# Attention scores on two halves of the systolic array, and a substitution ahead of two transfers, in a hybrid attention and delta-rule block

## The edit

`att_scores` makes one product per head, on the 64 rows that hold its queries and keys, where one product on 128 rows made two heads; the products of the upper heads go to bank 1 and of the lower heads to bank 3, 256 columns of each. The copies out of PSUM read both banks. As bank 1 has other users, the scores of the even chunk wait until ScalarE has read the queries' rows out of it (`q_eps`), and L842, which writes to bank 1, waits until the odd scores are copied (`sO`). On GpSimd `back_rows` runs ahead of the two DMAs of `decay_in`. On ScalarE the exponential E moves from slot 12 to slot 26, and the copy into `blk` goes ahead of the other chain step of its slot.

```diff
@@ -593,12 +593,11 @@
             causal(0)
             for p in range(PAIRS):
                 power_of("length", "k_eps", row[:, 1, :], row[:, 4, :], p)
+                back_rows(p)
                 if p + 1 < PAIRS:
                     pool.wait_ge(sem("egb"), p + 1)
                     pool.wait_ge(sem("am"), p + 1)
                     decay_in(p + 1)
-                back_rows(p)
-                if p + 1 < PAIRS:
                     causal(p + 1)
                     unit_blocks(p + 1)
                     power_of("rms", "o_eps", row[:, 8, :], row[:, 9, :], p)
@@ -837,6 +836,7 @@
 
                 pe.wait_ge(sem("y_out"), nth("y_out", 5, p))
                 pe.wait_ge(sem("u_other"), p + 1)
+                pe.wait_ge(sem("sO"), PAIRS) if isinstance(p, int) else pe.wait_ge(sem("sO"), p + 2)
                 pe.wait_ge(sem("q_eps"), p + 1)
                 for x in range(4):
                     mm = pe.matmul(C[0:CH, 1, x * CH:x * CH + CH], Yz[:, 1, x, 0:CH], Um[:, x, CH:P], start=True, stop=True)
@@ -894,17 +894,20 @@
                     tr = pe.transpose(C[:, 3, u * P:u * P + P], qr[:].rearrange("p h d -> p (h d)")[:, u * P:u * P + P], ident[:])
                 tr.then_inc(sem("q_cols"), 1)
 
-            def att_scores(i, n):
+            def att_scores(i, n, chain):
 
                 if n == 0:
                     pe.wait_ge(sem("qTc"), i + 1)
                     pe.wait_ge(sem("kvS"), i + 1)
+                    if chain:
+                        pe.wait_ge(sem("q_eps"), i)
                 else:
                     pe.wait_ge(sem("sE"), i + 1)
                 for j in range(2):
-                    o = C[:, 3, :].rearrange("p (b j c) -> p j b c", b=2, j=2)[:, j]
-                    mm = pe.matmul(o, qT[:, n, 2 * j:2 * j + 2, :].rearrange("p a c -> p (a c)"),
-                                   kS[:, :, CH * n:CH * n + P], start=True, stop=True)
+                    for b in range(2):
+                        R = slice(64 * b, 64 * b + 64)
+                        mm = pe.matmul(C[:, 1 + 2 * b, P * j:P * j + P], qT[R, n, 2 * j:2 * j + 2, :].rearrange(
+                            "p a c -> p (a c)"), kS[R, b, CH * n:CH * n + P], start=True, stop=True)
                 mm.then_inc(sem("scores"), 1)
 
             def att_turn(i, n):
@@ -966,7 +969,7 @@
                 if k == 5:
                     att_q(i, chain)
                 elif k in (6, 8):
-                    att_scores(i, (k - 6) // 2)
+                    att_scores(i, (k - 6) // 2, chain)
                 elif k == 13:
                     att_turn(i, 0)
                 elif k == 14:
@@ -1230,7 +1233,7 @@
 
             def qk_front(k, i):
 
-                if k == 12:
+                if k == 26:
                     act.wait_ge(sem("am"), i + 1)
                     for x in range(4):
                         h, t = x // 2, x % 2
@@ -1312,14 +1315,15 @@
                     if c == 1:
                         r.then_inc(sem("o_sum"), 1)
 
+            def rows_copy(p):
+
+                act.wait_ge(sem("x_prod"), nth("x_prod", 0, p))
+                act.activation(blk[:].rearrange("p x i j -> p (x i j)"), C[:, 0, 0:256], ACT.Copy).then_inc(sem("vu_out"), 1)
+
             def inverse_k(k, p):
 
 
-                if k == 5:
-                    act.wait_ge(sem("x_prod"), nth("x_prod", 0, p))
-                    act.activation(blk[:].rearrange("p x i j -> p (x i j)"), C[:, 0, 0:256],
-                                   ACT.Copy).then_inc(sem("vu_out"), 1)
-                elif k in (9, 11, 13):
+                if k in (9, 11, 13):
                     act.wait_ge(sem("x_prod"), nth("x_prod", (k - 7) // 2, p))
                     act.activation(VU[:].rearrange("p v x c -> p (v x c)"), C[:, 0, 0:384],
                                    ACT.Copy).then_inc(sem("vu_out"), 1)
@@ -1343,7 +1347,8 @@
                                    ACT.Copy).then_inc(sem("qTc"), 1)
                 elif k == 10:
                     act.wait_ge(sem("scores"), 2 * i + 2)
-                    act.activation(flat(sO[:]), C[:, 3, :], ACT.Copy).then_inc(sem("sO"), 1)
+                    act.activation(sO[:].rearrange("p (b j) c -> p b (j c)", b=2), C[:, 1:4:2, 0:256],
+                                   ACT.Copy).then_inc(sem("sO"), 1)
                 elif k in (11, 12):
                     n = k - 11
                     m = (sE, sO)[n]
@@ -1373,6 +1378,8 @@
                 for k in range(32):
                     split(pos, k)
                     if chain:
+                        if copy_at(k) == 5:
+                            rows_copy(i - 1)
                         chain_k(stage_at(k), i - 1)
                     if k in (9, 17, 25):
                         pad_in(i, k // 8 - 1)
@@ -1403,6 +1410,8 @@
                 split(Pos(4 * U_GA + LEAD), n)
                 if n in LAST_AT:
                     chain_k(stage_at(LAST_AT[n]), PAIRS - 1)
+                    if copy_at(LAST_AT[n]) == 5:
+                        rows_copy(PAIRS - 1)
                     inverse_k(copy_at(LAST_AT[n]), PAIRS - 1)
                 if n >= 56:
                     b = n - 56
@@ -1847,9 +1856,10 @@
             def att_k(k, i):
                 if k == 7:
                     dve.wait_ge(sem("scores"), 2 * i + 1)
-                    s = C[:, 3, :].rearrange("p (r c) -> p r c", r=4)
-                    dve.tensor_scalar(sE[:, :, 0:CH], s[:, :, 0:CH], cst[:, ds(C_PREV + i, 1)], None, ALU.add)
-                    dve.tensor_scalar(sE[:, :, CH:], s[:, :, CH:], 1.0, None, ALU.mult).then_inc(sem("sE"), 1)
+                    s = C[:, 1:4:2, 0:256].rearrange("p b (j c) -> p b j c", j=2)
+                    e = sE[:].rearrange("p (b j) c -> p b j c", b=2)
+                    dve.tensor_scalar(e[:, :, :, 0:CH], s[:, :, :, 0:CH], cst[:, ds(C_PREV + i, 1)], None, ALU.add)
+                    dve.tensor_scalar(e[:, :, :, CH:], s[:, :, :, CH:], 1.0, None, ALU.mult).then_inc(sem("sE"), 1)
                 elif k == 9:
                     dve.wait_ge(sem("sE"), i + 1)
                     dve.tensor_reduce(sm[:, 0, 0:4], sE[:], AX.X, ALU.max).then_inc(sem("row_max"), 1)
```

## What the kernel has to compute

```python
# branch A: 32 query heads of 64, 4 key heads, window of two chunks of 64 frames
s = jnp.einsum('bnqhgd,bnkhd->bnhgqk', qc, kw) * (ATT_HEAD_DIM ** -0.5)
s = jnp.where(valid[None, :, None, None, None, :], s, -jnp.inf)
m = jnp.maximum(jnp.max(s, axis=-1, keepdims=True), sink)
e = jnp.exp(s - m)
prob = e / (jnp.sum(e, axis=-1, keepdims=True) + jnp.exp(sink - m))
o = jnp.einsum('bnhgqk,bnkhd->bnqhgd', prob, vw)
# branch B: 16 heads of 128, chunk-parallel gated delta rule
decay = jnp.exp(jnp.where(causal, gcum[..., :, None] - gcum[..., None, :], -jnp.inf))
a_mat = jnp.einsum('bnhid,bnhjd->bnhij', k_beta, k) * decay * strict
sol = lax.linalg.triangular_solve(eye + a_mat, rhs, left_side=True, lower=True, unit_diagonal=True)
qk = jnp.einsum('bnhid,bnhjd->bnhij', q, k) * decay
```

## The kernel as it stood

| | |
|---|---|
| median of 3 runs | 1907.46 us (1907.27 to 1907.67) |
| the profiled execution | 1907.71 us, its span 1905.9 us |
| granted TensorE clock, mean | 0.998 of full speed |
| TensorE busy | 1887.0 us (99%) |
| VectorE busy | 1250.8 us (66%) |
| ScalarE busy | 1039.5 us (55%) |
| GpSimd busy | 105.6 us (6%) |
| mean DMA rate | 183 GB/s |

### Profiler output for the unedited kernel

One profiled execution on the slowest core, in us unless ns is written; L12 is line 12 of the kernel. 1 busy time (PEld: TensorE's weight loads), 2 busy tenths in 40 slices (PEclk: granted clock), 3 DMA queues, 4 the chain that ended last, 5 costly groups with the idle time before them and its releaser, 6 DMA issues.

```text
span 1905.9 us, 27743 instructions
## 1 busy us (share of the span) xinstructions
PE 1887.0 (99%) x9497; PEld 1585.5 (83%) x9497; DVE 1250.8 (66%) x2189; ACT 1039.5 (55%) x2108; POOL 105.6 (6%) x208
## 2 busy tenths in 40 slices
PE   9999999999999999999999999999999999999997
PEld 8888888888888888888888788888888888888886
DVE  6658888898888665655666776555555555545555
ACT  4447776667767554555444655544444445444442
POOL 2001022111220100000000000000000000000000
PEclk9999999999999999999999999999999999999999
DMA  8666565555654657665565465556555555665552
GB/s 318 208 157 179 149 146 138 116 165 130 151 132 142 193 189 248 198 199 190 195 245 181 152 219 199 190 185 197 181 194 189 186 183 191 224 207 189 196 199 89
DMA packets 204180, 349.63 MB, mean 183 GB/s; under 512 B 6768, under 2 KB 73024, under 8 KB 203088
## 3 DMA queue, kind: packets, MB, share of 16 engines
q1 hardware_dynamic: 200704, 334.00, 52.7%
q0 software_dynamic: 3264, 14.47, 5.6%
q10 hardware_dynamic: 144, 0.26, 0.0%
HBM read 344.32 MB, written 2.10 MB: 182 GB/s over the span
## 4 chain that ended last, share of the span: by engine, by line
PE 83%; DVE 9%; issue 4%; POOL 2%; ACT 2%; DMA 1%; DVEq 1%; ACTq 0%; POOLq 0%; SPq 0%
PE dense L658 23%; PE dense L660 23%; PE dense L659 23%; PE dense L646 5%; PE dense L648 3%; DVE lo L1518 2%; DMA raw<-in_w_in_dram 1%; POOL less L571 1%; POOL sub L574 1%; PE chain L822 1%; PE chain L1104 1%; DVE pad L1689 0%; DVE qd L1814 0%; PE chain L924 0%; PE chain L916 0%
## 5 line engine op out<-in xcount | busy, mean ns | idle before, releaser
L1518 DVE TENSOR_TENSOR lo<-raw,hi 128x512 fp32r<-128x512 f32 x1252 | 843.0, 691 | 427.2 <-ACT hi L1154 423.8
L1154 ACT ACTIVATE hi<-raw 128x512 fp32r<-128x512 f32 x1252 | 777.0, 630 | 632.3 <-PE dense L660 611.5
L658 PE MATMUL dense<-hi,xs 128*128 128x512 f32 x1376 | 540.0, 392 | 1.8 <-DVE xs L2081 1.1
L660 PE MATMUL dense<-lo,xs 128*128 128x512 f32 x1376 | 536.2, 390 | 0.0
L659 PE MATMUL dense<-hi,xs 128*128 128x512 f32 x1376 | 535.9, 389 | 0.0
L646 PE MATMUL dense<-xs,hi 128*128 128x512 f32 x1024 | 379.9, 410 | 0.0
L658 PEld LDWEIGHTS dense<-hi,xs 128*128 128x128 f32 x1376 | 258.4, 188 | 55.8 <-DVE xs L2081 2.0
L660 PEld LDWEIGHTS dense<-lo,xs 128*128 128x128 f32 x1376 | 258.4, 188 | 53.9
L659 PEld LDWEIGHTS dense<-hi,xs 128*128 128x128 f32 x1376 | 258.5, 188 | 52.4
L648 PE MATMUL dense<-xs,lo 128*128 128x256 f32 x1024 | 286.3, 280 | 0.0
L646 PEld LDWEIGHTS dense<-xs,hi 128*128 128x128 f32 x1024 | 192.5, 188 | 42.9 <-DVE lo L1518 3.1
(11 more groups left out here) (327 smaller groups left out, 1435.7 us busy)
## 6 DMA issues: line engine op xcount, KB each, us to landing
raw<-in_w_in_dram SPq DMA_DIRECT2D x115, 1024.0 KB, 5.1
raw<-in_w_ffn_gate_dram SPq DMA_DIRECT2D x44, 1024.0 KB, 5.1
raw<-in_w_ffn_up_dram SPq DMA_DIRECT2D x44, 1024.0 KB, 5.1
raw<-in_w_ffn_down_dram SPq DMA_DIRECT2D x44, 1024.0 KB, 5.0
raw<-in_w_br_att_dram SPq DMA_DIRECT2D x16, 1024.0 KB, 5.1
raw<-in_w_br_dn_dram SPq DMA_DIRECT2D x16, 1024.0 KB, 5.0
raw<-in_w_out_dram SPq DMA_DIRECT2D x16, 1024.0 KB, 5.1
raw<-in_w_ple_gate_dram SPq DMA_DIRECT2D x16, 1024.0 KB, 5.0
```

The source lines that it names most:

```text
L658: pe.matmul(o, ah, hi[:, s, :], start=(k == 0), stop=False)
L660: mm = pe.matmul(o, ah, lo[:, s, :], start=False, stop=(k == nk - 1))
L1154: act.activation(parts(pos, n)[0], raw[:, slot, off:off + 512], ACT.Copy).then_inc(sem("hi_ready"), 1)
L1518: dve.tensor_tensor(wl, raw[:, slot, off:off + 512], wh.bitcast(F32), ALU.subtract).then_inc(sem("lo_ready"), 1)
```

## Timing with the edit

About level: a run takes 0.3% more time than it did.

| | before | after |
|---|---|---|
| median of 7 runs | 1907.69 us (1907.27 to 1907.90) | 1913.52 us (1913.34 to 1913.88) |
| profiled span | 1905.9 us | 1911.9 us |

The ratio is 1.003, 95% interval 1.002 to 1.0041: slower by 5.8 us. The time lies inside the predicted range (1902 to 1914), 0.5 us under its upper end and 4.2 us above the predicted 1909.3, on the side of "slower", to which 0.30 was given. Two rivals have nearly this time, the second (1913.3) and the first (1913.0); the time alone can't say which of them holds. The granted clock is 0.998 in both.

A forecast was written before the change was run, and what follows sets the result against it. TensorE, busy 99% of the span, was taken as the bound, its listed loop waits being for VectorE. -0.3 (first turn) - 0.3 (L822) + 2.5 (L842) = +1.9 us, on the median 1909.3 us; range 1902 to 1914.

The forecast's parts named there:

- slower: Whole kernel: measurably slower, by more than the about 0.2% that can be told (above 1911.3 us); chance 0.30.
- Rival 2: Score products: the row halves don't overlap, each group costs 0.44 us more than forecast; +5.9, 1913.3 us; chance 0.10.
- Rival 1: Slots 11 to 16: Em holds VectorE up for its full length, 5.2 us at L842; 1913.0 us in all; chance 0.20.
- Em's price: VectorE, slots 11 and 12: Em, landing later, delays the chain to L842 by 0.7 us a turn, bounds 0 and 1.09.
- The relief ahead of it: Slot 11: the transposes start 0.35 us earlier, 0.23 from the vanished collision with Em and 0.12 from the shorter first group.
- what the substitution gains: GpSimd: starting 0.63 us sooner, ahead of the G transfers, the substitution gains 0.4 us a turn, bounds 0.27 to 0.63.
- E's delay: ScalarE, slot 26: E ahead of three splits makes VectorE's chain to L822 0.4 us later, bounds 0 to 0.43.
- L822 comes when it came: First level product: E's 0.4 us loss offsets the substitution's 0.4; 0.05 us gained in each of 6 turns, 0.3 in all.
- the score group: TensorE: eight overlapping 128-column score records take 0.98 us instead of 1.12, 0.14 saved per group, bounds -0.30 to 0.44.
- The first turn: First of eight turns, without a chain: its two score groups save 0.3 us.
- the second group's saving: Second score group of each of the other seven turns: its 0.14 us is lost at L842, VectorE being late.
- No change that can be measured: Whole kernel: time within 0.2% of before, 1903.6 to 1911.3 us; chance 0.55.

The follow-up runs named there:

- the run with the mask addition later: Changed kernel with causal (the mask addition Em) moved behind unit_blocks on GpSimd: 1907.74 us, ratio 0.9999 to the kernel before.
- the run with both edits: Changed kernel with causal (Em) behind unit_blocks and the exponential E in slot 30 instead of 26: 1904.49 us, ratio 0.9981 to the kernel before.
- both and the old scores: Changed kernel with Em behind unit_blocks, E in slot 30, and the score products, copies and waits of before: 1904.43 us, ratio 0.9982 to the kernel before.

## Looking back

### Why the prediction was right or wrong

**Right.** The mechanism and the place of the loss: Em lands 10.7 us after L821, in slot 11, beside the split behind the transposes; `qd` is freed; L822's wait shrinks; a new loss shows at L781. Both places that lose are waits of TensorE for VectorE, as the bound had it. The two halves of the rows overlap.

**Wrong: the size of Em's price.** "I take 0.7" for what Em costs VectorE, between 0 and 1.09. The split was held 0.87 us. The relief ahead of it, 0.35 in the forecast, was 0.22: the transposes start 10.36 us after L821 (392.34 - 381.98) where they started 10.58 after L822. The step gave L842 0.35 us later, counted from L822; measured is 402.02 - 381.98 = 20.04 us against 398.55 - 379.17 = 19.38, 0.66 later. Rival 1, which takes the full 1.09, is nearer: 5.2 us for L842, where 4.6 were measured in the table. The forecast had itself computed "0.8 late" for Em's due time and took 0.7 in case Em came later; it came 0.2 later than computed, and the split still met nearly all of it.

**Wrong: what the substitution gains.** With the earlier copy it starts 0.62 us sooner, counted from ScalarE's `qd` (370.53 to 372.42 before, 373.62 to 374.89 after), as forecast (0.63). One more of its operations then runs beside the splits, five instead of four that take 0.57 us or more. That gives the row-based lower bound, 0.63 - 0.36 = 0.27, and 0.234 x 7 / 6 turns = 0.27 was measured; 0.4 was taken, and the reason given for more ("later operations are also the shorter ones") was worth nothing.

**Right: E's delay, and setting it against that gain.** From one L842 to the next level product of slot 7 the run with the mask addition later takes 42.76 us and the run with both edits 42.33 (means of six turns): E costs that chain 0.43, and 0.4 was forecast. The same stretch is 42.61 before and 42.79 after, 0.18 more, which is 0.43 - 0.27 and little else. TensorE pays E's delay at L781 (0.36 in each of six turns), and L821 comes as much later as TensorE does, so its wait falls by what the substitution gained alone. "L822 comes when it came" failed by the size of the gain. In the table this part is +2.14 - 1.41 = +0.7 us instead of -0.3: one microsecond of the miss.

**Wrong: the score group.** From the first score record to the second dense product it takes 388.15 - 387.17 = 0.98 us, the forecast's number, but the change of shape comes on top ahead of that: 387.17 - 386.22 = 0.95 from the level product to the first record, against 0.87. So a group gains 0.14 - 0.08 = 0.06 here, 0.047 in the mean where nothing waits (1.756 to 1.709), a third of the 0.14. The first turn gave 0.05 instead of 0.3. In the forecast's terms the eight records with their change of shape take 0.98 + 0.08 = 1.06 and not 0.09 + 0.89. The measure that was to show the step right, 0.98, could not see the miss, since it began behind the first change.

**Only in part: the second group's saving is lost at L842.** With the scores alone 0.8 of 1.0 us is given back there. With the orders of the changed kernel the group at the last product costs 2.148 with the old scores and 2.160 with the new ones, 0.1 us over the loop.

**Chances.** "No change that can be measured" had 0.55, and the kernel is measurably slower. With 0.87 for Em (L842 0.87 - 0.35 = 0.52 later, 3.6 us in 7 turns) and 0.27 for the substitution (6 x (0.4 - 0.27) = 0.8) the same sum, with its -0.3 for the first turn, is +4.1, beyond the 3.8 us that can be told: the two sizes decided it, and L842's own bounds reached to 5.2. The time lies in the range because this was drawn past the slower rivals; "the forecast alone would have 1904 to 1911". Rival 1 comes nearest in its terms too (5.2 and 0.6 for 4.6 and 0.7 us), though L842's wait, 0.90 us a turn, stays just under the 0.95 that it asked for. Rival 2 has nearly the measured time from a cause that the scores alone refute.

Not settled: 0.45 us ahead of the loop, where the first small group (L894 before) starts anywhere between 141.4 and 142.5 us in the kernels run here; and 0.7 us between dense products of the loop.

### What to carry to other kernels

A transfer that is issued later moves the instruction that consumes it, and that instruction takes a place beside other work: look up what runs on VectorE at the new time, and if a GpSimd instruction with two inputs from SBUF meets VectorE's two-input instructions on the path, charge nearly all that is left of it (0.87 of 1.01 us and 0.35 of 0.48 here), or put it where VectorE's chain has ended (here 3.4 us better than the kernel before, with no instruction less). A delay on the chain that feeds two waits of the bounding engine is paid at the first of them and leaves the second as long as it was; a gain between the two shortens the second. Look for both places: the first may be too short to stand in a list of waits, as at L781. When a product changes shape, measure from the record ahead of it, not from its own first record.

### What was unexpected

The weights come slowly while G lands, though G is only 0.26 MB. The changed kernel's DMA view from 370 to 395 us in 40 slices (busy tenths, GB/s), and the queues (packets, MB, share of 16 engines):

```profile
DMA  9910000000069999999999499869698884289994
GB/s 388 356 36 0 0 0 0 0 0 0 0 67 282 347 377 383 367 367 382 388 398 102 13 33 33 26 20 33 20 33 26 26 33 23 89 311 392 387 357 139
...
q1 hardware_dynamic: 3612, 3.63, 42.9%
q0 software_dynamic: 96, 0.26, 32.4%
```

From about 383.8 to 391.2 us the queues move 13 to 33 GB/s at busy shares of 0.4 to 0.9, where weights alone move about 350 to 400. No engine is seen waiting for weights there, so no cost shows. Whoever moves this transfer should look at what is loaded beside it.

The last product of the inverse starts 0.026 us later behind its dense product with the new scores (0.374 with both edits against 0.348 with both and the old scores, in the mean of seven turns; it waits for nothing listed there). The new wait for `sO` stands there; whether it is the cause wasn't tried.
